# A decoder step on one core: the prompt's softmax sums by two VectorE sums instead of the accumulators of ScalarE's exponentials

### What is the reference?

```
def sparse_attend(q, k_sel, v_sel, valid):
    ...
    s = jnp.einsum('btgrd,btkgd->btgrk', qg, k_sel).astype(F32) * (HEAD_DIM ** -0.5)
    s = jnp.where(valid[:, :, None, None, :], s, NEG)
    pr = jax.nn.softmax(s, axis=-1).astype(v_sel.dtype)
    o = jnp.einsum('btgrk,btkgd->btgrd', pr, v_sel)
```

### What does the change do?

The eight exponentials of each block no longer write sums through an accumulator. Before each reciprocal, VectorE takes one sum over the keys of all eight heads of the block, from the exponentials in SBUF, and waits for it.

```diff
@@ exp_prompt (ScalarE)
                 for h in range(8):
                     ins = act.activation(probs_p[i][:, h, :], probs_p[i][:, h, :], ACT.Exp, bias=nmx_p[i][:, h:h + 1],
-                                         scale=HD ** -0.5, accum_out=sums_p[i][:, h:h + 1])
+                                         scale=HD ** -0.5)
                 ins.then_inc(sem("exp_p_ready"), 1)
@@ prompt_probs (VectorE)
                 dve.wait_ge(sem("exp_p_ready"), i + 1)
+                own.link(dve.reduce_sum(sums_p[i], probs_p[i], AX))
                 own.link(dve.reciprocal(rsum_p[i], sums_p[i]))
                 dve.tensor_tensor(probs_p[i], probs_p[i], rsum_p[i].unsqueeze(2).to_broadcast([P, 8, SEEN[i]]), ALU.mult
                                   ).then_inc(sem("probs_p_ready"), 1)
```

### What does the profiler show before the change?

How to read it: one execution, slowest core, us unless ns; L and a number is a source line. 1 busy time by engine, 2 the same in 40 slices (tenths; PEclk the granted TensorE clock), 3 DMA queues, 4 the chain that set the end, 5 groups by cost and what they waited for, 6 DMA issues and landing times.

```text
span 1649.2 us, 21588 instructions
## 1 busy us (share of the span) xinstructions
PE 1559.0 (95%) x7946; PEld 1217.0 (74%) x7946; DVE 1192.0 (72%) x1616; ACT 823.3 (50%) x826; POOL 152.7 (9%) x228
## 2 busy tenths in 40 slices
PE   5999899699999999879799999999999999999997
PEld 4665545599999756645588888888888888888885
DVE  2996734544444369974598987888878889788886
ACT  2013420333332231453367767767677676776763
POOL 3001301000000023774000000000000000000000
PEclk9999899899999999999899999999999999999999
DMA  9240314565551433544469999999999999999984
GB/s 310 106 152 10 102 64 154 181 194 164 176 179 58 154 105 108 157 104 115 179 252 326 403 322 320 366 311 387 315 326 367 324 387 315 326 354 329 383 312 159
DMA packets 174484, 385.81 MB, mean 234 GB/s; under 512 B 29590, under 2 KB 78871, under 8 KB 174250
## 3 DMA queue, kind: packets, MB, share of 16 engines
q1 hardware_dynamic: 167042, 369.09, 63.9%
q0 software_dynamic: 7344, 15.38, 3.5%
HBM read 377.55 MB, written 7.19 MB: 233 GB/s over the span
## 4 chain that ended last, share of the span: by engine, by line
PE 83%; DVE 11%; ACT 3%; issue 1%; DMA 1%; POOL 1%; DVEq 0%; ACTq 0%; POOLq 0%
PE psum L1457 78%; DVE zone L2880 2%; ACT arena L996 1%; PE psum L2220 1%; DVE parts L3071 1%; DMA arena<-state_conv_b 1%; DVE arena L3115 1%; DVE zone L2887 1%; PE psum L1662 0%; DVE zone L2767 0%; PE psum L1465 0%; PE psum L1670 0%; ACT parts L1383 0%; DVE parts L3057 0%; POOL zone L845 0%
## 5 line engine op out<-in xcount | busy, mean ns | idle before, releaser
L1457 PE MATMUL psum<-parts 128*128 128x512 f32 (+3 forms) x5100 | 1040.4, 365 | 23.6 <-DVE parts L2644 8.6
L1457 PEld LDWEIGHTS psum<-parts 128*128 128x128 f32 (+1 forms) x5100 | 871.2, 188 | 181.6 <-issue 9.1
L3071 DVE TENSOR_TENSOR parts<-arena,parts 128x2048 fp32r<-128x2048 f32 (+1 forms) x280 | 604.2, 2168 | 107.3 <-ACT parts L1383 106.0
L1383 ACT ACTIVATE parts<-arena 128x2048 fp32r<-128x2048 f32 (+1 forms) x280 | 509.7, 1822 | 219.8 <-PE psum L1457 203.0
L1457 PE MATMUL psum<-arena 128*128 128x320 f32 (+13 forms) x1312 | 277.1, 398 | 7.7 <-ACT arena L996 2.0
L1457 PEld LDWEIGHTS psum<-arena 128*128 128x128 f32 (+3 forms) x1312 | 180.5, 176 | 99.0 <-issue 45.2
L1457 PE MATMUL psum<-arena,zone 128*128 128x512 f32 (+7 forms) x438 | 111.5, 512 | 6.6 <-ACT arena L996 3.2
L1176 ACT ACTIVATE parts<-arena 128x1024 fp32r<-128x1024 f32 x66 | 67.5, 1057 | 98.8 <-PE psum L1457 98.8
L2668 DVE TENSOR_TENSOR parts<-arena,parts 128x1024 fp32r<-128x1024 f32 x66 | 78.7, 1223 | 23.6 <-ACT parts L1176 23.6
L996 ACT ACTIVATE arena<-psum 128x512 f32<-128x512 f32 (+6 forms) x106 | 57.3, 590 | 76.9 <-PE psum L2082 21.2
L1457 PEld LDWEIGHTS psum<-arena,zone 128*128 128x128 f32 (+4 forms) x438 | 48.1, 159 | 57.5 <-issue 49.7
(11 more groups left out here) (399 smaller groups left out, 880.4 us busy)
## 6 DMA issues: line engine op xcount, KB each, us to landing
arena<-o_we_down SPq DMA_DIRECT2D x88, 1024.0 KB, 6.0
arena<-o_we_gate SPq DMA_DIRECT2D x64, 1024.0 KB, 7.1
arena<-o_we_up SPq DMA_DIRECT2D x64, 1024.0 KB, 6.0
arena<-o_we_gate SPq DMA_DIRECT2D x32, 768.0 KB, 4.4
arena<-o_we_up SPq DMA_DIRECT2D x32, 768.0 KB, 4.3
arena<-e_w_in SPq DMA_DIRECT2D x7, 2048.0 KB, 18.0
arena<-e_w_gate SPq DMA_DIRECT2D x11, 1024.0 KB, 5.5
arena<-e_w_up SPq DMA_DIRECT2D x11, 1024.0 KB, 8.2
```

Source lines behind the costliest of these rows:

```text
L1383: act.activation(hi_piece(i, words), raw_piece(i, words), ACT.Copy).then_inc(behind("piece_hi"), 1)
L1457: return pe.matmul(dst, w, m, start=start, stop=stop)
L3071: dve.tensor_tensor(lo_piece(i, words), raw_piece(i, words), hi_piece(i, words).bitcast(F32), ALU.subtract).then_inc(behind("piece_lo"), 1)
```

### What were the times without the change?

| | |
|---|---|
| median of 3 runs | 1652.41 us (1651.43 to 1653.96) |
| the profiled execution's own time | 1650.81 us |
| its span in the profile | 1649.2 us |
| TensorE matmul busy | 1559.0 us (95%) |
| VectorE busy | 1192.0 us (72%) |
| ScalarE busy | 823.3 us (50%) |
| TensorE's mean granted clock | 0.981 of full speed |
| 680 to 700 us: TensorE, VectorE, ScalarE busy; clock | 16.50, 19.00, 12.49 us; 0.91 |
| 700 to 720 us | 14.99, 18.99, 14.02 us; 1.00 |
| 720 to 740 us | 15.04, 9.78, 6.95 us; 0.93 |

### What happened to the run time?

The edit hardly moved the run time (+0.23%).

The changed kernel takes 1656.96 us (median of 10 runs, 1653.71 to 1658.93), the kernel before 1652.64 us beside it (10 runs, 1650.85 to 1653.96). The ratio is 1.0023, with a 95% interval of 1.0015 to 1.0032: slower by about 4 us. The forecast was 1653.6 us in a range of 1651.3 to 1656.3 us. The profiled execution took 1658.61 us, with a span of 1657.0 us and a mean granted clock of 0.975; it is one of the longer ones, so its 7.8 us over the span of before are not the difference to be explained, which is that of the medians.

A forecast was written before the change was run, and what follows sets the result against it. VectorE sets the pace around the change, TensorE after the attention nearly to the end. Sums of 3.6 us move TensorE's third group by +1.4 us on 1652.4; ScalarE's gain is swallowed. Predicted 1653.6 us, range 1651.3 to 1656.3.

The forecast's parts named there:

- +1.4 us: TensorE's third group of block 1 transposes begins at 722.2 us instead of 720.80, and this delay reaches the end.
- has room: VectorE's first sum comes before the product of block 0, which was said to have room for it; no size given.
- strongest way to slower: TensorE's wider gap before block 1 lowers its granted clock, costing 3 us more, 1657 us; chance of slower 0.12.
- What ScalarE gave up: ScalarE's 16 accumulator reads go; block 1's eight give 0.5 to 1.5 us, about 0.5 counts, swallowed by the product wait.
- The slack: TensorE reached block 1's transposes at 718.15 us, but ScalarE held its third group until 720.80 us.

### Why was the prediction wrong?

**The main cause.** The change made the kernel slower by 4.3 us (1656.96 for 1652.64) because its two VectorE sums stand in front of VectorE's product of block 1, for which TensorE's transposes wait, and made that product late by 4.4 us. Adding the sums to the kernel before, with ScalarE's accumulators kept, cost as much (1655.88 for 1651.93). Moving block 1's sum and product two bisection rounds forward in the changed kernel took it away (1652.18 for 1651.93).

**The direction of the mechanism was right.** The prediction said that VectorE sets the pace there, that the sums cost their full length, and that TensorE would come to wait for the product of block 1. The sums took 1.21 and 2.29 us, forecast with their waits as 1.25 and 2.32.

**The failed step: "+1.4 us" for what reaches the end.** The late product was forecast to move TensorE's third group of transposes, and with it the end, by 1.4 us. It cost 4.3 us. The term was mis-sized twice, and both times by something other than the sums.

- The product was taken to be late by the 3.6 us of the sums. It came 4.4 us late: in the trace of the sums alone it ended 20.8 us after the scaling of block 1's maxima (700.20 to 720.96), before 16.4 us (701.08 to 717.44). The sums with their waits are 3.6 us of that, as forecast. The rest is the product of block 0, which the sum ahead of it pushed behind the start of a GpSimd add, so that it took 3.22 us for 1.50; shorter stalls on later one-element instructions gave some 0.9 us back. TensorE's third group of transposes began 2.4 us late, not 1.4; 0.8 us of the difference is the later product and 0.2 us the way from the product's end to that group, 1.4 us where 1.2 was taken. The prediction said that the product of block 0 "has room". It had: with the sums alone TensorE waited 1.24 us for it and still began its next work on time. But VectorE works in a fixed order, and what one product loses the next one gets.
- The half clock was left out of the sum. With the sums alone TensorE's idle before block 1 was 3.69 us, and the work behind it ran at half clock: 1.97 for 1.15 us and 3.68 for 1.99 us, 2.5 us more together. In the changed kernel the same two pieces took 1.61 and 3.68 us, 2.2 us more. With 20 useless transposes in that idle of 3.69 us both ran at full clock, and the kernel took 1653.81 us against 1651.63, that is +2.2 us instead of +4.0. The traces thus give 2.4 us of wait and 2.2 to 2.5 us of clock; how much of the median is clock stays open, because the intervals of these two runs overlap (1.0007 to 1.0027, 1.0017 to 1.0037).

The prediction had this as its strongest way to slower, at 1657 us with 3 us for the clock, and gave slower only 0.12. The measured time, 1656.96 us, is that case, with one more microsecond of wait and somewhat less of clock. The rows gave reason for a higher chance, not for certainty. The trace before shows the clock at 0.91 from 680 to 700 us, with half-clock work behind an idle of 3.19 us, and at 0.93 from 720 to 740 us, with half-clock work behind one of 2.19 us. But an idle of 2.51 us ahead of 708.35 us was followed by work at full clock.

**What ScalarE gave up was right and worth nothing.** The eight exponentials of block 1 took 3.30 us where they took 4.04 with the reads. In the trace after, TensorE's idle ahead of the scores of pair 2 had grown from 1.20 to 3.10 us, some 0.7 us of it by the shorter exponentials of block 0, and those scores ran at half clock (6.34 for 3.65 us). That looked like the main cause in the trace, and it was not: filling that idle brought the scores back to 3.65 us and left the time at 1656.38 us, because the scores' loss was hidden behind the late product. With the product moved forward, accumulators kept or dropped gave 1650.97 and 1652.18 us; their intervals (0.9984 to 1.0002, 0.9991 to 1.0012) don't separate them, so whether dropping them costs about 1 us by itself is open.

**The slack was right in the traces.** The prediction let TensorE's own wait for ScalarE hide the first 2.2 us of a late product. In the traces it hid 2.0 us: a product 4.4 us late moved the third group of transposes by 2.4 us. With the change in block 1 alone the product was 2.3 us late, and the work behind the transposes began 1.2 us late, of which 0.84 us was half clock. That kernel took 1652.97 against 1651.63 us, an interval that reaches from no loss to 0.16%, so the time alone doesn't show the slack.

### What carries over to other kernels?

Work put in front of a product on an engine without idle time delays everything behind it on that engine; look for the next consumer of each product there, how much of the delay its own wait hides, and whether the product can stand earlier in the order, which here cost nothing and took the whole loss away. When a change opens or widens a gap of some microseconds in TensorE's work in a stretch where the granted clock already dips, work out what the work behind the gap costs at half clock and give that case a real chance, not a tail; the length of the gap alone did not tell here. A stretch that runs slower in the trace after is not yet the cause: ask whether something later was waiting for another engine anyway.

### What did the runs show of the hardware?

- A VectorE product of two SBUF tiles and a GpSimd add got in each other's way, and whoever came second waited: 1.50 us for the product and 3.79 us for the add when the product began first, 3.22 and 2.90 us when the add did. VectorE's sum of 128x1024 elements took 1.21 us, though a GpSimd add of 128x256 elements ran wholly beside it (701.88 to 702.50 us) and the larger add over its last 0.5 us; the maxima over as many elements took 1.22 us. The Trainium skill, "SBUF — State Buffer", section "Who interferes with whom", has this rule: a VectorE instruction with two SBUF inputs contends with GpSimd's reads and the order of issue decides who waits, while a reduction never contends. The traces agree on all three points.
- Behind an idle of 3.69 us TensorE's granted clock was 0.66 over 720 to 730 us, of its levels of 1.2 and 2.4 GHz, and 1.00 in the run in which that idle was filled down to 1.33 us. The length of the last idle alone doesn't tell: the clock also fell behind 1.39 us in the changed kernel and behind 1.56 and 0.69 us in the kernel with both sums, the accumulators kept and the product two rounds earlier, and it stayed full behind 2.51 us in the kernel before. The Trainium skill, "TensorE: Matmul & The Clock Gate", section "What's actually happening", says that the clock is halved after TensorE has been idle; the pair of runs with and without the filling agrees. The falls behind the shorter idles are not explained by it here.
- The eight reads of ScalarE's accumulators cost 0.74 us in block 1 (4.04 - 3.30); the VectorE sum in their place took 2.29 us, three times as much. The sum took 1.21 us over the 128 keys of block 0 and 2.29 us over the 256 of block 1.
